# Merging GpSimd's mask additions into one instruction for each region

**Profiler page.** One profiled execution on the slowest core, in us unless ns is written; L12 is line 12 of the kernel. 1 busy time (PEld: TensorE's weight loads), 2 busy tenths in 40 slices (PEclk: granted clock), 3 DMA queues, 4 the chain that ended last, 5 costly groups with the idle time before them and its releaser, 6 DMA issues.

```text
span 795.8 us, 11508 instructions
## 1 busy us (share of the span) xinstructions
PE 755.9 (95%) x4534; PEld 527.6 (66%) x4534; DVE 405.6 (51%) x730; ACT 310.3 (39%) x554; POOL 29.1 (4%) x42
## 2 busy tenths in 40 slices
PE   4999999999997999999899999999999999999997
PEld 2597785454794443453253247977788999999885
DVE  2683704568646121221031148767557888888543
ACT  3453103556525001010010045745346666666433
POOL 0000120033000000000000000030000000000000
PEclk9999999999999999999999999999899999999999
DMA  9882112989369997999999996106202544585201
GB/s 371 356 325 113 61 45 106 359 294 396 128 252 376 402 427 317 434 423 425 430 428 419 420 428 249 82 0 254 90 2 106 212 170 159 199 362 216 109 0 54
DMA packets 19242, 198.96 MB, mean 250 GB/s; under 512 B 2144, under 2 KB 2528, under 8 KB 3840
## 3 DMA queue, kind: packets, MB, share of 16 engines
q1 hardware_dynamic: 18288, 194.80, 60.8%
q0 software_dynamic: 624, 3.28, 1.0%
q10 hardware_dynamic: 288, 0.30, 0.1%
HBM read 197.32 MB, written 1.05 MB: 249 GB/s over the span
## 4 chain that ended last, share of the span: by engine, by line
PE 74%; DMA 15%; DVE 6%; ACT 4%; issue 1%; SPq 0%; DVEq 0%; ACTq 0%
DMA ring<-in_w_up 11%; PE banks L1540 10%; PE banks L1130 8%; PE banks L1818 7%; PE banks L1793 6%; PE banks L1801 5%; PE banks L1797 5%; PE banks L1576 4%; DVE w_lo L1867 2%; PE banks L1327 2%; PE banks L1088 2%; DMA ring<-in_w_mod 2%; PE banks L1156 2%; PE banks L1160 2%; PE banks L1158 2%; PE banks L1347 2%
## 5 line engine op out<-in xcount | busy, mean ns | idle before, releaser
L1867 DVE TENSOR_TENSOR w_lo<-ring,w_hi 128x1024 fp32r<-128x1024 f32 (+1 forms) x122 | 145.8, 1202 | 77.9 <-ACT w_hi L708 27.9
L1540 PE MATMUL banks<-ring,att 128*64 128x512 f32 x512 | 117.8, 601 | 8.5 <-DMA ring<-in_w_up 4.1
L1540 PEld LDWEIGHTS banks<-ring,att 128*64 128x64 f32 x512 | 41.3, 138 | 83.1 <-issue 71.3
L708 ACT ACTIVATE w_hi<-ring 128x1024 fp32r<-128x1024 f32 x50 | 52.0, 1053 | 38.7 <-PE banks L1130 23.5
L2233 DVE TENSOR_TENSOR lat<-lat,banks 128x512 f32<-128x512 f32 x8 | 5.5, 687 | 106.7 <-PE banks L1540 106.7
L1793 PE MATMUL banks<-h_hi,w_hi 128*128 128x256 f32 x352 | 51.4, 285 | 0.7 <-ACT h_hi L1023 0.7
L1000 ACT ACTIVATE w_hi<-ring 128x1024 fp32r<-128x1024 f32 x44 | 46.2, 1052 | 13.2 <-PE banks L1801 13.2
L1801 PE MATMUL banks<-h_lo,w_hi 128*128 128x256 f32 x352 | 49.7, 284 | 0.0
L1797 PE MATMUL banks<-h_hi,w_lo 128*128 128x256 f32 x352 | 49.4, 283 | 0.0
L1793 PEld LDWEIGHTS banks<-h_hi,w_hi 128*128 128x128 f32 x352 | 45.8, 192 | 2.3 <-ACT h_hi L1023 1.2
L1801 PEld LDWEIGHTS banks<-h_lo,w_hi 128*128 128x128 f32 x352 | 45.5, 192 | 0.2
(11 more groups left out here) (367 smaller groups left out, 1458.2 us busy)
## 6 DMA issues: line engine op xcount, KB each, us to landing
ring<-in_w_up SPq DMA_DIRECT2D x21, 2048.0 KB, 11.0
ring<-in_w_mod SPq DMA_DIRECT2D x11, 2048.0 KB, 8.4
ring<-in_w_gate SPq DMA_DIRECT2D x10, 2048.0 KB, 16.3
ring<-in_w_down SPq DMA_DIRECT2D x9, 2048.0 KB, 16.6
ring<-in_w_in SPq DMA_DIRECT2D x8, 2048.0 KB, 17.7
ring<-in_w_gate SPq DMA_DIRECT2D x12, 1024.0 KB, 10.1
ring<-in_w_up SPq DMA_DIRECT2D x12, 1024.0 KB, 11.1
ring<-in_w_down SPq DMA_DIRECT2D x9, 1024.0 KB, 17.1
```

The source lines that it names most:

```text
L708: nc.scalar.activation(chunk_part(w_hi, chunk, c), chunk_src(chunk, c), ACT.Copy).then_inc(chunk_hi[stage], 1)
L1540: last = nc.tensor.matmul(bank[2 + j][CAP * e:CAP * (e + 1), :], xs[:, k, at:at + CAP], slot(n + e, KD)[:, k, :], start=(k == 0), stop=(k ...
L1867: return V.tensor_tensor(dst, src, high.bitcast(F32), ALU.subtract)
```

**Timings so far.**

| | before |
|---|---|
| time, median of 3 | 796.98 us (795.52 to 797.84) |
| profiled execution | 797.84 us |
| its span | 795.8 us |
| granted TensorE clock | 0.991 |
| PE busy | 755.9 us (95%) |
| DVE busy | 405.6 us (51%) |
| ACT busy | 310.3 us (39%) |
| POOL busy | 29.1 us (4%), 42 instructions |
| L645, bias mask adds | 16 instructions, 12.6 us, 819 ns each |
| L660 / L665, causal mask adds | 4 / 4 instructions, 3.8 / 2.8 us |
| L2036, DVE scalings | 32 instructions, 479 ns the shortest, 486 the median, 1009 the longest |
| L1867, DVE w_lo subtractions | 122 instructions, 1202 ns each |
| DVE, w_lo subtraction at 527.06 | 1.52 us |
| POOL, last four adds (L665) | from 524.67, for 2.83 us |
| chain that ended last | PE 74%, DMA 15%, DVE 6%, ACT 4% |

**Reference program.**

```python
# neighbourhood attention, one row of the grid
s = einsum('bhqd,bjkhd->bhqjk', qr, kr) * scale
s = s + bias                                   # relative bias
s = where(col_in, s, MASK_VALUE)               # 16 columns of 64
p = softmax(concatenate([s, s_ctx], -1), -1)
# forgetting attention, one block of queries
s = einsum('bhtd,bshd->bhts', qi, k) * scale
s = s + ci[..., :, None] - c[:, :, None, :]    # cumulated decay
s = where(kpos <= qpos, s, -inf)               # causal
p = softmax(s, -1)
```

**Modification.** Three loops of GpSimd additions become one instruction each over the same elements: 2 x 8 instructions of 128x256 become 2 of 128x2048 (the bias mask), and 4 + 4 of 128x256 become 1 + 1 of 128x1024 (the causal mask). Operands, semaphores and waits are as they were.

```diff
@@ -641,10 +641,8 @@
                                bias_d[:, 2048 * half:2048 * (half + 1)]).then_inc(in_bias, 16)
                 pool.wait_ge(in_bias, 16 * (half + 1))
                 b = arena[:, 2048 * half:2048 * (half + 1)].rearrange("p (a n) -> p a n", n=GRID_W)
-                for i in range(0, 32, 4):
-                    ins = nc.gpsimd.tensor_tensor(b[:, i:i + 4, :], b[:, i:i + 4, :],
-                                                  namask.unsqueeze(1).broadcast_to([P, 4, GRID_W]), ALU.add)
-                ins.then_inc(bias_ready, 1)
+                nc.gpsimd.tensor_tensor(b, b, namask.unsqueeze(1).broadcast_to([P, 32, GRID_W]),
+                                        ALU.add).then_inc(bias_ready, 1)
                 pool.wait_ge(bias_ready, half + 1)
 
             pool.wait_ge(logits_part, 1)
@@ -656,15 +654,11 @@
             pool.wait_ge(sg_zero, 1)
 
             pool.wait_ge(prod2_a, copied(PROD2, at2("nck", 3))[1])
-            for h in range(0, H, 2):
-                ins = nc.gpsimd.tensor_tensor(nck0[:, h:h + 2, :], nck[:, h:h + 2, 0:P],
-                                              tri.unsqueeze(1).broadcast_to([P, 2, P]), ALU.add)
-            ins.then_inc(nck_done, 1)
+            nc.gpsimd.tensor_tensor(nck0[:, :, :], nck[:, :, 0:P], tri.unsqueeze(1).broadcast_to([P, H, P]),
+                                    ALU.add).then_inc(nck_done, 1)
             pool.wait_ge(nck_done, 1)
-            for h in range(0, H, 2):
-                ins = nc.gpsimd.tensor_tensor(nck[:, h:h + 2, P:T], nck[:, h:h + 2, P:T],
-                                              tri.unsqueeze(1).broadcast_to([P, 2, P]), ALU.add)
-            ins.then_inc(nck_done, 1)
+            nc.gpsimd.tensor_tensor(nck[:, :, P:T], nck[:, :, P:T], tri.unsqueeze(1).broadcast_to([P, H, P]),
+                                    ALU.add).then_inc(nck_done, 1)
 
             pool.wait_ge(ATT[1]["scores"], len(UNITS2))
             pool.dma_start(g_row, gfin_d.broadcast_to([P, D])).then_inc(in_gfin, 16)
```

**Forecast.** TensorE, almost without a gap in the first attention, was taken as the bound, so its delays there should reach the end. 3.2 + 4.1 + 0.4 = 7.7 us, less 0.3 us, gave 804.4 us, range 797.5 to 807.5.

**Effect.** Change in run time: +0.53%.

The changed kernel takes 801.17 us (median of 16 runs, 799.03 to 803.48); the kernel before took 797.06 us (median of 16, 795.52 to 800.28) beside it. The ratio is 1.0053, 95% interval 1.0044 to 1.0063: slower by about 4.2 us (0.0053 x 797.06). The profiled execution took 800.54 us, its span 798.5 us.

The account below looks back on a forecast made before the run.

Parts of the forecast that it names:

- The waits seen before mean a hold for one instruction, so merging lengthens the hold: VectorE beside GpSimd's mask additions: an exclusive hold one instruction long, about 0.8 us before, the whole half once merged.
- A merged addition lasts 5.5 us: GpSimd's bias mask, first half: merging saves little fixed time, so the addition runs from 161.94 to 167.4 us.
- The first half costs 3.2 us: First attention: scalings starting at 162.07 wait and end at 168.3, so TensorE's transposes at 165.10 come 3.2 us later.
- The second half costs 4.1 us: Addition from 179.30 to 184.8: scalings of 179.82 end at 185.7, so TensorE's transposes of 181.60 move by 4.1 us.
- The causal masks cost 0.4 us: The w_lo subtraction of 522.43 waits some 1.5 us more, of which perhaps 0.4 us reaches the end.
- Nothing in the dense stretch gives it back; 0.3 us come off for waits saved elsewhere: First attention's dense TensorE stretch recovers none of the delay; 0.3 us is taken off the 7.7 us sum.

**Why the prediction was right, and which terms were too large.**

**The main cause.** A merged mask addition on GpSimd keeps VectorE's plain scalings (a tensor times one factor for each partition, SBUF to SBUF) waiting for its whole length. With eight short additions for each half the contested pairs of scalings (the fifth and the ninth, one beside each half) took 1.74 and 1.36 us; with one long addition they took 5.16 and 4.46 us, and TensorE, which had no idle time there, stopped for 1.53 and 2.27 us. What shows it to be the cause: with only the two contested pairs of scalings written in the form that also sums its result, and all masks still merged, the scalings took 0.74 us each inside GpSimd's 4.54 us, and the kernel took 797.65 us, 1.0001 of the kernel before. The same form in the kernel before changed nothing that the timing shows (0.9990, interval 0.9975 to 1.0006).

The forecast was 804.4 us, that is 7.4 us slower than before, with a chance of 0.82 for slower; measured were 801.17 us, 1.0053 of before, or 4.2 us. The direction and the mechanism came out, the size was nearly twice too large. Step by step:

- **The waits seen before mean a hold for one instruction, so merging lengthens the hold.** Right. From 1.52 against 1.20 us for a subtraction that started 0.44 us ahead of GpSimd's end, the forecast read a wait for the rest of an instruction. Waiting out the 0.44 us would have given 1.64 us, so the fit was loose by 0.1 us. After the change a single scaling took 4.757 us beside an addition of 4.79 us, and by the same count it too ran on some 0.2 us before GpSimd's recorded end (162.24 + 4.757 - 0.49 = 166.51, against 166.72).
- **A merged addition lasts 5.5 us.** Too large: 4.79 and 4.52 us. The eight short ones took 6.28 us, part of it their own waits for VectorE; the shortest of them took 0.717 us, so each start that was saved is worth some 0.2 us, an estimate ((8 x 0.717 - 4.52) / 7 = 0.17), which the forecast called little.
- **The first half costs 3.2 us.** Mis-sized: 1.75 us. The stop is 1.53 us in the trace, and the matmuls behind it start at 167.64 instead of 166.12, though that trace ran 0.23 us ahead at 160 us. Besides the shorter hold, the first scaling of the pair got in 0.09 us ahead of GpSimd and ran in 0.49 us, so the transposes of the first head were on time. The forecast treated the pair as one instruction that waits once. Which engine is ahead was a matter of 0.1 us here: with the bias masks merged alone GpSimd had started 0.77 us ahead of the pair, and TensorE stopped for 1.00 us.
- **The second half costs 4.1 us.** Mis-sized: 2.34 us (the matmuls behind it came 3.86 us late in all, of which 1.52 were there already). About 1.0 us of the error is the hold; the rest is that the transposes needed only the first of the two scalings to start (the second ended at 185.80, they started at 185.46), and that GpSimd started 0.2 us earlier relative to TensorE.
- **The causal masks cost 0.4 us.** Wrong in size: nothing seen. The subtraction beside them waited 0.27 us more, the next one 0.31 us less. With the causal masks merged alone the ratio was 1.0001 (0.9985 to 1.0017); with the bias masks merged alone it was 1.0041.
- **Nothing in the dense stretch gives it back; 0.3 us come off for waits saved elsewhere.** Some 0.6 us came back. TensorE was 3.86 us late at 196 us, 3.25 us at 215 us. ScalarE had waited 3.22 us for the first half of the output weights; that transfer, issued 3.86 us later, landed 9.6 us after its issue instead of 11.2, the wait became 1.57 us, and TensorE's stop of 0.48 us for ScalarE at 197.92 was gone. Why the transfer was quicker stays open. The 3.25 us still stood at 345 us, and 3.46 us at 494 us.

The sum of the two halves is 1.75 + 2.34 - 0.6 = 3.5 us by the trace; the timing says 4.2 us, with 3.5 at the lower end of its interval. The rest goes with the clock: the 33 runs of the changed kernel had a mean granted clock of 0.9907, the 31 of the kernel before, timed on another occasion, 0.9924. A straight line through these 64 times against their clocks, with one step for the change, puts the change at 3.3 us (plus or minus 0.3) at equal clock, an estimate.

Whether TensorE's stops lower the clock, or it fell by chance, is not settled, but the record leans to the stops. With the bias masks merged alone, and with the first merged addition held back into a gap between scalings, the clock fell from 1.00 to 0.50 (1.2 GHz) shortly after TensorE had stopped for 2.15 and 2.38 us, which cost a further 1.6 to 1.7 us; in the changed kernel's own trace it stayed at 1.00 after the stop of 2.27 us. These three kernels together had a mean clock of 0.9907 (53 runs); the kernel before, the causal masks merged alone and the scalings in the other form, where those stops are missing, had 0.9923 (51 runs). With the additions in two it was 0.9917 against 0.9920, which shows nothing.

The two profiled spans differ by 2.7 us only. In that execution of the kernel before, the clock stood at 0.50 from 564 to 570 us, and in that of the changed kernel it did not; the same w_lo subtraction came 1.61 us later than before at 585 us (586.69 against 585.08), where 3.46 us had stood at 494 us.

The Trainium skill, "SBUF — State Buffer", Who interferes with whom, says that of VectorE and GpSimd the one that issues first gets the shared port pair for the whole instruction. By that rule the first scaling of the pair, 0.09 us ahead, should run at once and the second should wait: the trace agrees, 0.488 and 4.757 us. The same section excepts the form of the scaling that writes out its accumulator: the trace agrees, 0.74 us beside a GpSimd addition of 4.54 us.

**What to carry to other kernels.**

Fewer and longer instructions on an engine that has time to spare save only its own time; where its instructions keep those of a busier engine waiting, the length of one is about the longest wait that it can impose on one of the other's, and short ones let the other engine in between. Before merging, look for the other engine's instructions that stretch beside it, and count how many of them in a row stand on the critical path, as each can wait once. If the long instruction is wanted, change the form of the few instructions that meet it (here that removed the whole loss), or move it into a gap that is long enough (here the trace shows that wait gone, and the timing does not confirm the gain by itself).

**What was not expected of the hardware.**

- The engines take turns instruction by instruction. With two GpSimd additions of 2.36 and 2.53 us and two scalings, the scalings took 2.51 and 2.57 us: splitting in two brought little, 1.0040 of before (1.0020 to 1.0059).
- The hold works both ways. The merged bias addition took 4.79 us where a scaling had started 0.09 us ahead of it, and 4.51 to 4.56 us elsewhere; the second merged causal addition took 3.27 us behind a subtraction, the first of the same size 2.40 us.
- The form of the scaling that also sums its result took 0.74 to 0.75 us beside GpSimd, with long and with short additions alike, and another 0.08 us to read the sum out; the plain one takes 0.49 us with GpSimd idle. From the equal times it did not wait; no run has this form with GpSimd idle.
- The granted clock of TensorE falls to its lower level (0.50 of full speed, 1.2 GHz) for a few microseconds at places that differ from trace to trace: in the kernel before from 205 to 208 us, behind a stop of TensorE of 1.16 us, and with the first merged addition held back into a gap from 187 to 189 us, where 16 matmuls took 3.59 us instead of 1.92. A like stop of 1.17 us, with the scalings in the other form, was not followed by it. One such dip, 1.7 us, is half of the effect studied here, so the shifts above are read between dips.
